# Attention's columns projected ahead of the delta rule's gate, with attention's norms, rotation and transposes beside the gate's jobs

## The diff under test

Attention's three chunks come first (keys and values, then the two halves of the queries) and the gate's two chunks last. The block that normed, rotated and transposed is gone: its work is given to `project` as work beside the jobs. The squares follow the evacuation of the fifth, last column job of each tile; both square roots come after job 15; the query and key transposes of tiles 0 to 3 stand ahead of jobs 19, 21, 22 and 24, those of tile 4 after the last job. `project` gets two hooks for what comes after its jobs (`tensor_end`, `scalar_end`). The DeltaNet's gating multiplies follow attention's norms on VectorE, and its transposes come last on TensorE. The jobs rotate over 4 PSUM banks in place of 6. Scratch tiles are laid into tiles that are free then, small loads move from SyncE's queue to GpSimd's, and the attention mask is loaded in the block of the scores.

```diff
-                    beside = finish_beside(l, wst, g_O, gz, lambda t: NT + t + 1)
-                    project("zaproj", [(A["w_in"], O_GZ + CW * n) for n in range(2)] + [(A["w_in"], O_AQ + CW * n) for n in range(3)],
-                            [(n, "rows", t, None, [(gz[:, t, CW * n:CW * n + CW], 0, CW)], ACT.Silu) for n in range(2) for t in range(NT)] +
-                            [(2 + n, "rows", t, None, [(a[:, t, CW * n:CW * n + CW], 0, CW)], 1.0) for n in range(3) for t in range(NT)], beside, 6)(
-                                l, *weight_buffers(wst, "a", 2))
...
+                    Z_AT = 3 * NT
+                    ROOT_AT = Z_AT
+                    Z_BANK = (5, 1, 2, 3, 0)
+                    TURN_AT = (Z_AT + 4, Z_AT + 6, Z_AT + 7, Z_AT + 9)
...
+                    def scalar(act, i, evA):
+                        if i == 0:
+                            for t in range(NT):
+                                S.activation(fsq[:, 4 * t:4 * t + 4, :], Oh[:, 4 * t:4 * t + 4, :], ACT.Square).then_inc(s_sq, 1)
+                        if 2 * NT <= i < Z_AT:
+                            t = i - 2 * NT
+                            act.wait_ge(evA, i + 1)
                             if t >= 2:
                                 act.wait_ge(a_ms, t - 1)
                             S.activation(sq[:, t % 2, :], a[:, t, 0:NQK * ADH], ACT.Square).then_inc(a_sq, 1)
+                        if i == ROOT_AT:
+                            act.wait_ge(s_ms, 1)
+                            S.activation(fms[:, :], fms[:, :], ACT.Sqrt).then_inc(s_rt, 1)
+                            act.wait_ge(a_ms, NT + 1)
+                            S.activation(ms[:, :, :], ms[:, :, :], ACT.Sqrt).then_inc(a_rt, 1)
+                        for t, at in enumerate(TURN_AT):
+                            if i == at:
+                                q_evac(act, t)
+
+                    def scalar_end(act):
+                        q_evac(act, NT - 1)
+                        act.wait_ge(a_rp, NT - 1)
                         for t in range(NT):
+                            act.wait_ge(s_tr, t + 1)
+                            S.activation(yT[1][:, :, t * P:(t + 1) * P], v4(pb[Z_BANK[t]][:, :]), ACT.Copy).then_inc(s_ev, 1)
...
+                        normed(0)
+                        normed(1)
+                        normed(2)
+                        k_evac(0)
+                        k_evac(1)
+                        normed(3)
+                        k_evac(2)
+                        normed(4)
+                        k_evac(3)
+                        for t in range(NT):
+                            gated(t)
+                        k_evac(4)
+                        k_evac(5)
...
+                        def gained(t):
+                            pool.wait_ge(evA, Z_AT + NT + t + 1)
+                            G.tensor_tensor(v4(gz[:, t, :]), v4(gz[:, t, :]), fg[:, None, :].to_broadcast([P, 4, DH]), ALU.mult).then_inc(s_gg, 1)
+
+                        if n == 4:
+                            pool.wait_ge(a_ctx, 32)
+                            pool.wait_ge(s_in, 16)
+                            doubled(NT)
+                            doubled(0)
+                            doubled(1)
+                            doubled(2)
+                            gained(0)
+                            doubled(3)
+                            gained(1)
+                            gained(2)
+                            doubled(4)
+                            gained(3)
+                            gained(4)
...
+                    def tensor_at(pe, i):
+                        for t, at in enumerate(TURN_AT):
+                            if i == at:
+                                q_turn(pe, t)
+                                if t == 0:
+                                    k_turn(pe, 0)
+                                k_turn(pe, t + 1)
+
+                    def tensor_end(pe):
+                        q_turn(pe, NT - 1)
+                        k_turn(pe, NT)
+                        for t in range(NT):
+                            pe.wait_ge(s_y, t + 1)
+                            if t == 0:
+                                pe.wait_ge(a_evq, NT - 1)
+                            for h in range(4):
+                                last = tr(pb[Z_BANK[t]][:, h * P:(h + 1) * P], g_O[:, t, h * P:(h + 1) * P], ident)
+                            last.then_inc(s_tr, 1)
+
...
+                    columns = (2, 0, 1)
+                    project("zaproj", [(A["w_in"], O_AQ + CW * n) for n in columns] + [(A["w_in"], O_GZ + CW * n) for n in range(2)],
+                            [(j, "rows", t, None, [(a[:, t, CW * n:CW * n + CW], 0, CW)], 1.0) for j, n in enumerate(columns) for t in range(NT)] +
+                            [(3 + n, "rows", t, None, [(gz[:, t, CW * n:CW * n + CW], 0, CW)], ACT.Silu) for n in range(2) for t in range(NT)], beside, 4)(
+                                l, *weight_buffers(wst, "a", 2))
+                amask = sb(st, "a_mask", [P, 512 + 384])
```

More of the change, by code:

```diff
@@ L456, in tensor_at @@
                     last.then_inc(r_tr, 1)
-            def scalar(act, i):
+            def scalar(act, i, evA):
                 if i == 0:
@@ L619, in _ @@
                             last.then_inc(done, 1)
+                        if "tensor_end" in beside:
+                            beside["tensor_end"](pe)
                     @block.scalar
@@ L645, in _ @@
                             if "scalar" in beside:
-                                beside["scalar"](act, i)
+                                beside["scalar"](act, i, evA)
+                        if "scalar_end" in beside:
+                            beside["scalar_end"](act)
                     @block.vector
@@ L969, in _ @@
                             last.then_inc(s_tr, 1)
[L972 to L1032, removed]
@@ L1043, in stage_attention @@
                 "o_transposed", "o_evac")]
+            s_in, s_gg, s_sq, s_ms, s_rt, s_y, s_tr, s_ev, a_mask_in = [sem(n) for n in (
+                "fin_gain_in", "fin_gate_gained", "fin_squared", "fin_mean_square", "fin_root", "fin_gated", "fin_transposed", "fin_evac", "a_mask_in")]
             with ExitStack() as st:
                 a = sb(st, "a_qkv", [P, NT, QW + 2 * KVW])
-                with ExitStack() as wst:
-                    gz = sb(wst, "g_z", [P, NT, 512])
-                    beside = finish_beside(l, wst, g_O, gz, lambda t: NT + t + 1)
-                    project("zaproj", [(A["w_in"], O_GZ + CW * n) for n in range(2)] + [(A["w_in"], O_AQ + CW * n) for n in range(3)],
-                            [(n, "rows", t, None, [(gz[:, t, CW * n:CW * n + CW], 0, CW)], ACT.Silu) for n in range(2) for t in range(NT)] +
-                            [(2 + n, "rows", t, None, [(a[:, t, CW * n:CW * n + CW], 0, CW)], 1.0) for n in range(3) for t in range(NT)], beside, 6)(
-                                l, *weight_buffers(wst, "a", 2))
-                rot = sb(st, "a_rot", [P, 2, 4, ADH])
-                amask = sb(st, "a_mask", [P, 512 + 384])
                 gq = sb(st, "a_gq", [P, ADH])
@@ L1058, in stage_attention @@
                 kc = sb(st, "a_kc", [P, 2, KVW])
-                sq = sb(st, "a_sq", [P, 2, NQK * ADH])
                 ms = sb(st, "a_ms", [P, NT, NQK])
-                kd = sb(st, "a_kd", [P, NT + 1, AKV, 2, ADH])
                 qT = sb(st, "a_qT", [P, AH // 2, TOK])
                 kT = sb(st, "a_kT", [P, AKV, TOK + P])
[L1064 to L1069, removed]
+                yflat = yT[1][:, :, :].rearrange("p h s -> p (h s)")
@@ new lines, in stage_attention, with gpsimd @@
+                sq = yflat[:, 0:2 * NQK * ADH].rearrange("p (b n) -> p b n", b=2)
+                rot = yflat[:, 2 * NQK * ADH:2 * NQK * ADH + 8 * ADH].rearrange("p (j t e) -> p j t e", j=2, t=4)
+                with ExitStack() as wst:
+                    kd = sb(wst, "a_kd", [P, NT + 1, AKV, 2, ADH])
+                    gz = sb(wst, "g_z", [P, NT, 512])
+                    fg = sb(wst, "fin_g1", [P, DH])
+                    fms = sb(wst, "fin_ms1", [P, NT * 4])
+                    fsq = qT[:, :, :].rearrange("p j s -> p (j s)").rearrange("p (h e) -> p h e", e=DH)
+                    Oh = g_O[:, :, :].rearrange("p t (h e) -> p (t h) e", h=4)
+                    Z_AT = 3 * NT
+                    ROOT_AT = Z_AT
+                    Z_BANK = (5, 1, 2, 3, 0)
+                    TURN_AT = (Z_AT + 4, Z_AT + 6, Z_AT + 7, Z_AT + 9)
+                    def gpsimd(pool):
+                        pool.dma_start(kc[:, 0, :], A["cache_attn_k"][0, l, :, :, :].rearrange("t h d -> t (h d)")).then_inc(a_ctx, 16)
+                        pool.dma_start(kc[:, 1, :], A["cache_attn_v"][0, l, :, :, :].rearrange("t h d -> t (h d)")).then_inc(a_ctx, 16)
+                        pool.dma_start(gq[:, :], A["a_qnorm_g"][l, None, :].to_broadcast([P, ADH])).then_inc(a_small, 16)
```

(99 more changed lines are left out.)

## The computation

```python
(mq, mk, mv, mi, mf, mo, gqkv, ga, gb, gz, aq, ak, av, gates) = _split(h @ p['w_in'], IN_SPLITS)
...
# _gdn_branch: norm over each head, gain, gate
o = _rms(o_f + _flip(o_b), norm_g) * jax.nn.silu(gz.reshape(B, T, G_HEADS, G_DH).astype(F32))
...
# _attn_branch: 8 query heads and 2 key heads of 64
q = _rms(aq.reshape(B, T, A_HEADS, A_DH), qn_g)
k = _rms(ak.reshape(B, T, A_KV, A_DH), kn_g)
v = av.reshape(B, T, A_KV, A_DH)
if ctx_kv is None:
    return _attn_dense(q, k, v, sk).astype(aq.dtype), (k, v)
o = _attn_banded(_rope_2d(q), _rope_2d(k), v, ctx_kv[0], ctx_kv[1], sk)
```

## Where the time went without the edit

| what | value |
|---|---|
| time, median of 3 (lowest to highest) | 6252.59 us (6251.66 to 6260.26) |
| span of the profiled execution | 6243.0 us |
| PE, DVE, ACT, POOL busy share of the span | 82%, 54%, 22%, 52% |
| 860 to 872 us (attention's jobs), 12 us: busy PE, DVE, ACT, POOL; clock | 12.00, 0.00, 4.32, 4.61; 1.00 |
| 897 to 922 us (norms, rotation, transposes), 25 us: busy PE, DVE, ACT, POOL; clock | 7.73, 21.76, 2.99, 8.20; 0.52 |

### Its profile

The page is one execution under the profiler, slowest core; times in us unless marked ns, Lnnn a source line. Parts: engine busy times, 40 slices in busy tenths (PEclk is TensorE's granted clock), DMA queues, the critical chain, the costliest instruction groups (busy, mean ns, idle before and its releaser), DMA issues. The chain is left out here.

```text
span 6243.0 us, 68933 instructions
## 1 busy us (share of the span) xinstructions
PE 5143.2 (82%) x24692; PEld 3507.9 (56%) x24692; DVE 3382.4 (54%) x7407; ACT 1401.0 (22%) x3148; POOL 3267.9 (52%) x3110
## 2 busy tenths in 40 slices
PE   6978878986888888887769789789868888888787
PEld 5767878983444444443257678789734444444332
DVE  3355643137666666666333655421376666666663
ACT  2231233111222222222122312331112122222221
POOL 2123420227777777777621234202277777777775
PEclk8888988998999999999978889889989999999999
DMA  4310011239999999999933100122399999999998
GB/s 143 122 43 8 1 42 59 68 129 343 408 405 404 398 406 406 397 389 382 350 133 116 43 8 1 42 65 78 126 347 409 403 406 397 399 406 400 370 409 345
DMA packets 507311, 1530.52 MB, mean 245 GB/s; under 512 B 57411, under 2 KB 155667, under 8 KB 504661
## 3 DMA queue, kind: packets, MB, share of 16 engines
q0 software_dynamic: 369536, 1342.48, 55.0%
q1 hardware_dynamic: 134772, 181.44, 8.7%
q10 hardware_dynamic: 2656, 2.11, 0.1%
HBM read 1520.75 MB, written 5.09 MB: 244 GB/s over the span
## 5 line engine op out<-in xcount | busy, mean ns | idle before, releaser
L2152 PE MATMUL pb<-vb,x_diags 128*128 128x512 f32 x5120 | 2497.9, 612 | 645.0 <-DMA vb<-in_p_v,x_idx 632.2
L1949 DVE CUSTOM_DVE_ANT_0 ub<-ub,h 128x1024 f32<-128x1024 f32 x1280 | 1567.6, 1225 | 1086.7 <-DMA ub<-in_p_u,x_idx 1075.5
L2152 PEld LDWEIGHTS pb<-vb,x_diags 128*128 128x128 f32 x5120 | 874.0, 189 | 1546.4 <-issue 1309.7
L1888 POOL DMA_INDIRECT ub<-in_p_u,x_idx x1280 | 1314.0, 1027 | 486.4 <-issue 363.1
L1888 POOL DMA_INDIRECT vb<-in_p_v,x_idx x1280 | 1280.8, 1001 | 412.0 <-issue 279.8
L2118 PEld LDWEIGHTS pb<-h2T,Wq 128*128 128x128 f32 x2560 | 458.9, 192 | 502.8 <-issue 500.6
L2072 ACT ACTIVATE x_diags<-identity,x_coefs 128x128 f32<-128x128 f32 x1280 | 416.1, 392 | 545.3 <-PE pb L2152 490.0
L2118 PE MATMUL pb<-h2T,Wq 128*128 128x128 f32 x2560 | 470.4, 275 | 1.5 <-DMA Wq<-in_p_wq 0.9
L244 PE MATMUL pb<-e_Whi,hS_hi 128*128 128x256 f32 x1280 | 382.0, 298 | 38.3 <-DVE e_Wlo L1770 38.3
L245 PE MATMUL pb<-e_Wlo,hS_hi 128*128 128x256 f32 x1280 | 360.3, 281 | 0.0
L246 PE MATMUL pb<-e_Whi,hS_lo 128*128 128x256 f32 x1280 | 359.6, 281 | 0.0
(11 more groups left out here) (401 smaller groups left out, 8081.9 us busy)
## 6 DMA issues: line engine op xcount, KB each, us to landing
adaW<-in_ada_w SPq DMA_DIRECT2D x40, 1024.0 KB, 10.7
e_Wg<-in_w_in SPq DMA_DIRECT2D x24, 1024.0 KB, 6.1
ub<-in_p_u,x_idx POOLq DMA_INDIRECT x1280, 6.6
vb<-in_p_v,x_idx POOLq DMA_INDIRECT x1280, 6.6
m_W<-in_w_in SPq DMA_DIRECT2D x16, 1024.0 KB, 5.6
Wq<-in_p_wq SPq DMA_DIRECT2D x8, 2048.0 KB, 16.9
g_W<-in_w_in SPq DMA_DIRECT2D x10, 1024.0 KB, 5.4
yT<-in_ada_w SPq DMA_DIRECT2D x8, 1024.0 KB, 5.4
```

Of the source, the lines that this page charges most:

```text
L1888: G.indirect_dma_start(ring[:, n % RING, :], None, table, bass.IndirectOffsetOnAxis(ap=idx[:, i % LIVE, s:s + 1], axis=0)).then_inc(in_[n ...
L1949: V.tensor_tensor_reduce(out=ub[:, n % RING, :], in0=ub[:, n % RING, :], in1=h2[:, t, :], scale=1.0, scalar=0.0, op0=ALU.mult, op1=ALU.add ...
L2152: last = mm(pb[2 * (t % 2) + j][:, :], diag[:, n % DRING, :], vb[:, n % RING, 512 * j:512 * j + 512], start=(h == 0 and s == 0), stop=(h = ...
```

## On the chip

The kernel now needs 1.1% less time.

The changed kernel takes 6188.55 us (median of 4 runs, 6180.68 to 6195.03), the kernel before 6256.43 us in the same comparison; the ratio is 0.9886, 95% interval 0.9858 to 0.9913. With later runs both are known better: 57 runs of the kernel before, in three later comparisons, average 6249.4 us (6226.2 to 6278.2), and 8 of the changed one, these four among them, 6188.3 us. The gain is thus about 61 us, forecast were 36.

What follows compares the result with a forecast made beforehand. TensorE sets the pace except for 32 us before the scores, while VectorE norms and rotates. Scores 19 us sooner, less 1 to 2 us for overlap, give about 18 us a layer, 36 in all: 6216 us, range 6205 to 6233.

Steps and rivals of the forecast that it cites:

- The main cause of the gain: Before attention's scores: projecting attention's 15 jobs first lets squares, norms and rotation run beside the gate's ten jobs, some 29 us.
- VectorE's chain would start near 867 us: Attention stage, first layer: VectorE's norms and rotation would begin near 867 us, beside the gate's ten jobs.
- Free near 890 us: After about 20 us for five tiles and some 2 us for four key copies, VectorE is free just before the gate's end.
- The 1 to 2 us taken off for it: Deduction from the 19 us gain before the scores, because VectorE and GpSimd now overlap; left about 18 us a layer.
- The last job was to end near 896 us: End of the projection jobs: 26 transposes of four tiles among them, about 0.22 us each, add 5.6 us.
- The tail: From last job to scores: the gate's evacuation, gain, four multiplies, transposes, evacuation, last key copies and barrier, with hand-offs 7 us.
- The scores were forecast near 903 us: Start of attention's scores in the first layer: near 903 us, 19 us sooner than 922.25, before the 1 to 2 us deduction.
- Nothing downstream waits on an earlier load, so it reaches the end: After the attention stages: the saving of about 18 us a layer, 36 us in all, shows fully in the kernel's time.

## Review

### Why the prediction was right in direction and mechanism, and wrong in size

The forecast was 6216 us with a range of 6205 to 6233; the kernel takes 6188.6 us, 61 us (by means 6249.4 to 6188.3) below the kernel before, and not 36.

The main cause of the gain is the one forecast: VectorE's norms and rotation of attention's queries and keys, during which TensorE was mostly idle, now run beside the gate's ten projection jobs. With the order of the columns and all else left as changed, and the norms and transposes alone put behind the jobs again, the stretch from the end of the delta rule to the first scores went from 93 us back to 114 us in each layer, and the time from 6188.3 to 6231.8 us in the mean: 43.5 of the 61 us. The kernel before has 116 us there, and in all the whole stage gave 47 us.

Point by point:

- "VectorE's chain would start near 867 us": it did, at 867.03 us. "Free near 890 us": it came to the gate's multiplies at 892.7 us, since four of its multiplies waited beside GpSimd's gains and a subtraction of it (one took 1.94 us in place of 0.82, another 1.39 in place of 0.38). That cost 3.6 us in each layer. The 1 to 2 us taken off for it were the right kind of cost, and about half its size.
- The last job was to end near 896 us, 5.6 us later than before, for 26 transposes of 0.22 us that move in among the jobs. It ended near 892.7 us. The price came from a stretch in which the granted clock was 0.52; among the jobs the clock is 1.00 and four transposes take 0.43 us, 2.8 us for 26. And the sum left out that 20 transposes of the gated output leave the jobs at the same time. The row of jobs grew by 1.5 us, so the term was 4 us too large in each layer.
- The tail, from the last job to the scores, was forecast at 7 us, with only the last tile's gating in it. It took 9.4 us. Here the forecast had the wrong path. It let VectorE be free before the last job and had the scores wait for that job's gate columns; in fact VectorE reached the gating only when the jobs had ended. All 20 gating multiplies, 7.38 us, then stood one behind the other, and VectorE worked without a break from 867.03 to 900.70 us, 1.45 us before the scores.
- The scores were forecast near 903 us, or 904 to 905 us with the deduction for VectorE and GpSimd, and started at 902.15 us. That this is so near is luck in part: a row of jobs priced 4 us too long and a tail priced 2 us too short cancel in part. The delta rule before them ended 2.2 us later than in the other profile (808.6 against 806.4 us), so the stage itself shrank by 22.3 us, and by 24.9 us in the second layer. Of these, 1.3 and 3.1 us come from a term that the forecast lacks: the wait for the first weights fell from 8.4 and 10.1 us to 7.1 and 7.0, since the load of the gate's gain no longer stands ahead of them (with the small loads of the kernel before moved and nothing else it fell to 7.0 too, though the rest of that kernel's stage grew by about as much). This also is where the second layer, whose rows the forecast does not use, gained more. The two layers gave 47 us and not 36: 11 us of the miss.
- "Nothing downstream waits on an earlier load, so it reaches the end" held for the attention stage: when 42 us were put back there by taking the overlap away, 43.5 us came back. But the forecast took all other stages as fixed, and they are not. This is the step that failed most: the two expert stages came out at 1747 and 1752 us in the changed kernel and at 1754 and 1760 us before, for 14 us, though no line of them changed.

Why the expert stages changed is not known; some causes could be excluded. They are bound by gathers (indirect DMAs, each of 128 rows of 4 KB): where nothing slows them, DMA moves 409 GB/s. Busy time by stretch (busy us and count for PE, PEld, DVE, ACT, POOL, then clock, DMA share, GB/s) in the kernel before shows bouts in which it moves less:

```profile
2800.00:2840.00 40.00, 34.29 (x98) 16.98 (x98) 28.04 (x67) 8.83 (x23) 30.33 (x32) 1.00 1.02 409
2840.00:2880.00 40.00, 29.70 (x86) 14.57 (x84) 24.74 (x61) 7.07 (x18) 32.38 (x26) 1.00 0.95 342
2880.00:2920.00 40.00, 30.70 (x88) 15.24 (x88) 24.00 (x61) 8.57 (x23) 31.16 (x30) 1.00 0.97 370
2920.00:2960.00 40.00, 30.43 (x70) 11.55 (x69) 25.74 (x62) 10.57 (x29) 30.41 (x32) 1.00 1.03 409
```

and so does the same view of the changed kernel with 24 instructions, 21 us, put before the scores:

```profile
2560.00:2600.00 40.00, 30.67 (x89) 15.16 (x88) 23.88 (x59) 8.58 (x23) 31.47 (x29) 1.00 0.98 363
2600.00:2640.00 40.00, 32.32 (x94) 16.05 (x93) 25.83 (x65) 7.06 (x18) 30.86 (x31) 1.00 1.01 398
2640.00:2680.00 40.00, 34.47 (x99) 16.89 (x97) 26.79 (x66) 8.83 (x23) 30.25 (x32) 1.00 1.02 407
```

TensorE's clock is 1.00 in all of them. In the records of single packets such a bout shows as a tail: in a usual fortieth of the gathers 99% of the packets take up to 0.17 us, in such a bout that bound is 0.4 to 0.7 us, and the fortieth takes 44 to 51 us in place of 41. No other transfer stands beside it: from 2840 to 2880 us, at 342 GB/s, 3750 of the kernel before's 3752 packets are the gathers', as 4484 of 4486 are in the 40 us before. The changed kernel has such bouts too (368 GB/s at 2880 to 2920 us), but they cost it less in sum; some, as those in the 19th and the 27th fortieth, stand at the same place in the profiles of both kernels.

Shown is what it is not: which queue issues the eight small loads (moved back to SyncE's queue, expert stages of 1747.0 and 1753.7 us; moved to GpSimd's queue in the kernel before, with the mask's, 1755.0 and 1770.6 us), and not simply the idle time of the attention stage, since 24 tiny VectorE instructions that lengthen that stage by only 8.8 us raised the mean time by 26 us (by 20 us if each kernel is counted from the kernel before of its own comparison). Three long instructions that add 40 us raised it by 46 (by 40). So the rest of 15 us between the kernels lies within what adding a few instructions far away does to this program: 11 to 17 us with the 24 tiny instructions, 17 to 19 us with the same number of larger ones, 0 to 6 us with other edits of the changed kernel, each known to about 9 us. That it comes through the placement of the instruction stream was not shown, and what starts a bout stays open.

### What to carry to other kernels

When TensorE stands idle while VectorE prepares its next operands, order the products so that VectorE's inputs come first and let it work beside products that don't need it. What it gains is the idle stretch that goes (32 us behind the last product here), less what then stands serial behind the products (9.6 us), less what they grow by (1.5 us). For the serial part, add up the engine that works without a break, with its waits beside other engines, and not the engine that the work came from; and for the growth, count what leaves the busy stretch as well as what comes into it. Look too at what is loaded ahead of the first weights: with one small load there the wait for them was 1.3 and 3.1 us longer. Price work that moves into a busy stretch by durations from a busy stretch, not from the idle one that it leaves. And before a difference of 10 to 20 us in 6200 is explained, see whether an edit of no weight moves the time as much.

### What was not expected of the hardware

- Transposes of 128x128 in f32 cost 0.11 us each among products (clock 1.00) and 0.215 us in the stretch of transposes alone, which began behind 10.7 us of idle time (clock 0.52).
- A multiply of 0.82 us on VectorE took 1.94 us beside a GpSimd multiply of 1.29 us, and one of 0.38 us took 1.39. In all such waits cost VectorE's norms 3.6 us a layer, in each of the three profiles of the changed kernel and its variant with the loads moved.
- Stages bound by gathers, of 1747 us at best, came out up to 1771 us long with no instruction of theirs edited. The kernels whose timed runs all lay within 16 us (6181 to 6197 us, 12 runs) are the changed one and its variant with the loads moved; in every other kernel ten runs spread over 34 to 49 us.
